# A hybrid decoder step on one core: the state-space stage rebuilt, unrolled, and packed on TensorE

## The diff under test

All loops of the stage are written out. TensorE's step becomes: the state update with its two matmuls on partitions 0 to 31 and 32 to 63; the local states; the gate projection; the product of the samples with their old states, four matmuls of 256 columns whose results lie on the four strips of 32 partitions of bank 2; the transposes of the next step, and one small matmul that puts a second copy of the sample tokens on partitions 32 to 63; then y, the two heads in turn. VectorE picks each token's own sequence out of bank 2 (`picked`, `ysamp`), and a matmul with `unstack` adds it to y.

The decays no longer go through GpSimd and TensorE. The cumulative sums are turned once, stored in DRAM (`act_d`), and a DMA per head spreads a row over 128 partitions (`spread`). The sample decays `dec` come once for all steps. GpSimd's loop goes; VectorE scales and adds the states in one operation. dt moves from the masked decays to `xdt`. Banks 4 and 5 alternate for the gate projection. VectorE's wait for the last store of `sfin` (L1741) goes.

In the diff, dedented, "..." stands for what is left out; removed lines are those of the loops above.

```diff
# SyncE queue
+def load_decay(c):
+    for h in range(2):
+        sp.dma_start(spread[h][:], act_d[2 * c + h:2 * c + h + 1, 0:T].broadcast_to([P, T])).then_inc(
+            bc_loaded[h], 16)
 for u in range(RING):
     if u == 2:
         sp.wait_ge(S["xtail_out"], 32)
         sp.wait_ge(S["xbc_ready"], XC + 2)
         load_state(0)
         load_state(1)
+        sp.wait_ge(S["dec_loaded"], 32)
+        load_decay(0)
     slot_used("z2", "pppp", 0, u)
     unit("gs", "pppp", 0, u)
 for c in range(KC):
...
+    if c + 1 < KC:
+        sp.wait_ge(S["exp_ready"], c + 1)
+        load_decay(c + 1)
+    sp.wait_ge(bank_free[2], use("ssd", 2, c))
     sp.dma_start(ssm_pd[:, c:c + 1].rearrange("p c n -> p (c n)"), sfin).then_inc(S["sf_out"], 16)
     for b in range(2):
         sp.wait_ge(bank_free[b], use("ssd", b, 2 * c + 1))
     sp.dma_start(s1_d[:, c:c + 1].rearrange("p c b n -> p (c b) n"), s0[:, c % 2]).then_inc(st_out[c % 2], 16)
     if c % 2 == 1:
...
+        sp.wait_ge(bank_ready[5], use("ssd", 5, c // 2))
         u = c // 2
         unit(*(("gs", "pppp", 1, u) if u < RING else ("so", SO_UNITS, 0, u - RING)))
     if c + 2 < KC:
         sp.wait_ge(st_out[c % 2], 16 * (c // 2 + 1))
         load_state(c + 2)
...
# ScalarE, after the walk over "co"
 ac.wait_ge(S["w_arg"], 1)
 ac.activation(wend[:], wend[:], ACT.Exp).then_inc(S["w_exp"], 1)
+ac.wait_ge(S["acT_ready"], 1)
+ac.dma_start(act_d[:, 0:T], acT).then_inc(S["acT_out"], 16)
+ac.dma_start(act_d[:, T:T + NB], decT).then_inc(S["acT_out"], 16)
+ac.wait_ge(S["w_ready"], 1)
+ac.dma_start(wend[NS:2 * NS, 3], wend[0:NS, 3]).then_inc(S["wend_copied"], 16)
...
# ScalarE, the stage
...
+def turned_state(c):
+    for b in range(2):
+        ac.wait_ge(bank_ready[b], use("ssd", b, 2 * c))
+        ac.activation(s0T[:, 4 * b:4 * b + 4], bank[b][:].rearrange("p (b n) -> p b n", b=4),
+                      ACT.Copy).then_inc(bank_free[b], 1)
+ac.wait_ge(S["dec_loaded"], 32)
+ac.activation(dec, dec, ACT.Exp).then_inc(S["a_exp"], 1)
+turned_state(0)
+for c in range(KC):
+    if c:
+        ac.wait_ge(bank_ready[7], use("ssd", 7, c - 1))
+    for h in range(2):
+        ac.wait_ge(bc_loaded[h], 16 * (c + 1))
+        ins = ac.activation(cs[:, h], spread[h][:, P:T], ACT.Exp)
+    ins.then_inc(S["cs_exp"], 1)
+    ac.wait_ge(S["seg_ready"], c + 1)
+    ac.activation(mt[:, :, 0:NP], mt[:, :, 0:NP], ACT.Exp)
+    ac.activation(mt[0:NS, :, NP:T], mt[0:NS, :, NP:T], ACT.Exp).then_inc(S["exp_ready"], 1)
+    ac.wait_ge(bank_ready[2], use("ssd", 2, c))
+    if c:
+        ac.wait_ge(S["sf_out"], 16 * c)
+    ac.activation(s1T, bank[2][:, 0:P], ACT.Copy)
+    ac.activation(sfin, bank[2][:, P:2 * P], ACT.Copy).then_inc(bank_free[2], 1)
+    if c + 1 < KC:
+        turned_state(c + 1)
+    b = 4 + c % 2
+    ac.wait_ge(bank_ready[b], use("ssd", b, c // 2))
+    ac.wait_ge(S["y_done"], c + 1)
+    ac.activation(vb[:, c], bank[b][:, 0:T], ACT.Copy).then_inc(bank_free[b], 1)
...
# TensorE, after the cumulative sums
 for q, (lhs, rows) in enumerate(((ones[:], P), (ones[:], P), (blk[:], NS))):
     mm = nc.tensor.matmul(bank[7][0:rows, H * (3 + q):H * (4 + q)], lhs, dtA[0:rows, q], start=True, stop=True)
+pe.wait_ge(S["stack_ready"], 1)
+nc.tensor.matmul(bank[7][:, 6 * H:6 * H + NB], stack[0:NS], seqsel[:], start=True, stop=True)
+mm = nc.tensor.matmul(bank[7][:, 6 * H + NB:6 * H + NB + NS], stack[0:NS], ident[0:NS, 0:NS], start=True, stop=True)
 mm.then_inc(bank_ready[7], 1)
+fill("acT", 6)
+pe.wait_ge(bank_free[7], use("cum", 7))
+for q, (t0, rows) in enumerate(TOK):
+    nc.tensor.transpose(bank[6][0:H, t0:t0 + rows], nacum[0:rows, q], ident[0:rows, 0:rows])
+nc.tensor.transpose(bank[6][0:H, T:T + NS], seqsum[0:NS], ident[0:NS, 0:NS]).then_inc(bank_ready[6], 1)
 pe.wait_ge(S["sst_loaded"], 16)
...
# TensorE, the stage
+    pe.wait_ge(bank_free[6], use("ssd", 6, 2 * g) - 1)
+    for q, (t0, rows) in enumerate(TOK):
+        mm = nc.tensor.matmul(bank[6][0:rows, q * P:q * P + rows], xbcT[:, KC + g, t0:t0 + rows],
+                              xbcT[:, KC + G + g, t0:t0 + rows], start=True, stop=True)
+    mm.then_inc(bank_ready[6], 1)
+def group_tokens(g):
+    pe.wait_ge(bank_free[6], use("ssd", 6, 2 * g + 1) - 1)
+    for q in range(2):
+        nc.tensor.transpose(bank[6][:, q * P:(q + 1) * P], xbcT[:, KC + g, P * q:P * (q + 1)], ident[:])
+    nc.tensor.transpose(bank[6][0:NS, 2 * P:3 * P], xbcT[:, KC + g, NP:T], ident[:])
+    mm = nc.tensor.matmul(bank[6][NS:2 * NS, 2 * P:3 * P], xbcT[:, KC + g, NP:T], ident[:], start=True, stop=True)
+    mm.then_inc(bank_ready[6], 1)
+def to_tokens(c):
+    pe.wait_ge(bank_free[3], use("ssd", 3, c) - 1)
+    for q in range(2):
+        nc.tensor.transpose(bank[3][:, q * P:(q + 1) * P], xbcT[:, c, P * q:P * (q + 1)], ident[:])
+    nc.tensor.transpose(bank[3][0:NS, 2 * P:3 * P], xbcT[:, c, NP:T], ident[:])
+    mm = nc.tensor.matmul(bank[3][NS:2 * NS, 2 * P:3 * P], xbcT[:, c, NP:T], ident[:], start=True, stop=True)
+    mm.then_inc(bank_ready[3], 1)
+    pe.wait_ge(s0_loaded[c % 2], 16 * (c // 2 + 1))
+    for b in range(2):
+        pe.wait_ge(bank_free[b], use("ssd", b, 2 * c) - 1)
+        for n in range(4):
+            mm = nc.tensor.transpose(bank[b][:, n * P:(n + 1) * P], s0[:, c % 2, 4 * b + n], ident[:])
+        mm.then_inc(bank_ready[b], 1)
+def gate_columns(c, half):
+    for kk in range(8 * half, 8 * half + 8):
+        mm = nc.tensor.matmul(bank[4 + c % 2][:, 0:T], ring[:, c // 2 % RING, kk, c % 2 * P:(c % 2 + 1) * P],
+                              hT[:, kk], start=(kk == 0), stop=(kk == KC - 1))
+    return mm
+group_products(0)
+group_tokens(0)
+to_tokens(0)
+for c in range(KC):
+    g, k = c // 4, c % 4
+    pe.wait_ge(S["xw_ready"], c + 1)
+    pe.wait_ge(S["bexp_ready"], g + 1)
+    for r in range(2):
+        pe.wait_ge(bank_free[r], use("ssd", r, 2 * c + 1) - 1)
+        nc.tensor.matmul(bank[r][:], xw[NS * r:NS * (r + 1), 3], bexp[NS * r:NS * (r + 1)], start=True,
+                         stop=True).then_inc(bank_ready[r], 1)
+    pe.wait_ge(bank_free[2], use("ssd", 2, c) - 1)
+    nc.tensor.matmul(bank[2][:, 0:P], btok[:, 0], xw[:, 0], start=True, stop=True)
+    nc.tensor.matmul(bank[2][:, P:2 * P], xw[:, 1], btok[:, 0], start=True, stop=False)
+    nc.tensor.matmul(bank[2][:, P:2 * P], xw[:, 2], btok[:, 1], start=False, stop=True).then_inc(bank_ready[2], 1)
+    if k % 2 == 0:
+        pe.wait_ge(slot_loaded[c // 2 % RING], 16 * (ring0["gs"] + c // 8 + 1))
+    pe.wait_ge(bank_free[4 + c % 2], use("ssd", 4 + c % 2, c // 2) - 1)
+    gate_columns(c, 0)
+    gate_columns(c, 1).then_inc(bank_ready[4 + c % 2], 1)
+    pe.wait_ge(S["cs_ready"], c + 1)
+    pe.wait_ge(bank_free[2], use("ssd", 2, c))
+    for h in range(2):
+        for r in range(2):
+            q = 2 * h + r
+            mm = nc.tensor.matmul(bank[2][NS * q:NS * (q + 1), 2 * P:2 * P + 4 * HD], cs[:, h, P:P + NS],
+                                  s0T[:, 4 * r:4 * r + 4, HD * h:HD * (h + 1)], start=True, stop=True)
+    mm.then_inc(S["samp_ready"], 1)
+    if c + 1 < KC:
+        to_tokens(c + 1)
+    if k == 2 and g + 1 < G:
+        group_products(g + 1)
+    if k == 3 and g + 1 < G:
+        group_tokens(g + 1)
+    pe.wait_ge(S["m_ready"], c + 1)
+    pe.wait_ge(S["ysamp_ready"], c + 1)
+    pe.wait_ge(bank_free[7], use("ssd", 7, c) - 1)
+    hcs = [slice(HD * h, HD * (h + 1)) for h in range(2)]
+    for h, hc in enumerate(hcs):
+        nc.tensor.matmul(bank[7][hc, 0:P], xdt[:, 0, hc], mt[:, h, 0:P], start=True, stop=True)
+    for h, hc in enumerate(hcs):
+        nc.tensor.matmul(bank[7][hc, P:NP], xdt[:, 1, hc], mt[:, h, P:NP], start=True, stop=False)
+    for h, hc in enumerate(hcs):
+        nc.tensor.matmul(bank[7][hc, P:NP], s1T[:, hc], cs[:, h, 0:P], start=False, stop=True)
+    for h, hc in enumerate(hcs):
+        nc.tensor.matmul(bank[7][hc, NP:T], xdt[0:NS, 2, hc], mt[0:NS, h, NP:T], start=True, stop=False)
+    for h, hc in enumerate(hcs):
+        mm = nc.tensor.matmul(bank[7][hc, NP:T], ysamp[hc], unstack[hc], start=False, stop=True)
+    mm.then_inc(bank_ready[7], 1)
...
# VectorE, after the cumulative sums
...
+dve.mark(ve.tensor_scalar(nacum[:, 0:2], cum[:, 0:2], -1.0, None, ALU.mult))
+dve.mark(ve.tensor_scalar(nacum[0:NS, 2], cum[0:NS, 2], -1.0, None, ALU.mult))
+dve.mark(ve.tensor_copy(seqsum[0:NS], cum[0:NS, 5]))
+dve.mark(ve.tensor_copy(unstack[:], bank[7][:, 6 * H + NB:6 * H + NB + NS]))
+for q in range(4):
+    rows = slice(NS * q, NS * (q + 1))
+    at = 6 * H + 4 * (q % 2)
+    dve.mark(ve.tensor_copy(seqpart[rows], bank[7][rows, at:at + 4]))
+dve.wait(ve)
+dve.mark(ve.tensor_tensor(wend[:, 0], cum[:, 3], nacum[:, 0], ALU.add))
+dve.mark(ve.tensor_tensor(wend[:, 2], cum[:, 4], nacum[:, 1], ALU.add))
+dve.link(ve, ve.tensor_tensor(wend[0:NS, 3], cum[0:NS, 5], nacum[0:NS, 2], ALU.add))
 dve.link(ve, ve.tensor_tensor(wend[:, 1], wend[:, 0], cum[:, 4], ALU.add))
 ve.sem_inc(S["w_arg"], 1)
 ve.sem_inc(bank_free[7], 1)
+take("acT", 6)
```

(98 more changed lines are left out.)

232 lines of the change are left out of this document (26 added, 206 removed).

## The computation

```python
acum = jnp.cumsum(dt * a.astype(f32), axis=2)
seg = acum[:, :, :, None] - acum[:, :, None, :]
decay = jnp.exp(jnp.where(causal, seg, -jnp.inf))
cb = jnp.einsum('bcign,bcjgn->bcijg', cm, bm)
m = cb[..., None] * decay * dt[:, :, None]
y = jnp.einsum('bcijgk,bcjgkp->bcigkp', m, x)
w_end = jnp.exp(acum[:, :, -1:] - acum) * dt
local = jnp.einsum('bclgn,bclgk,bclgkp->bcgkpn', bm, w_end, x)
# s <- chunk_decay * s + local over the chunks (prompt: 2 of 128; sample: one of 4 per sequence)
y = y + jnp.einsum('bclgn,bcgkpn->bclgkp', cm, s_prev) * jnp.exp(acum)[..., None]
```

## The kernel as it stood

| what | us |
|---|---|
| median of 3 runs | 2333.31 (2328.95 to 2348.52) |
| the profiled execution, its own time | 2325.97 |
| its span | 2324.2 |
| TensorE busy | 2075.9 (89%) |
| VectorE, ScalarE, GpSimd busy | 664.5, 332.3, 86.0 |
| state-space stage, first to last matmul | 354.5 |
| mean granted TensorE clock | 0.923 |

### Profiler output for the unedited kernel

The page is one execution under the profiler, slowest core; times in us unless marked ns, Lnnn a source line. Parts: engine busy times, 40 slices in busy tenths (PEclk is TensorE's granted clock), DMA queues, the critical chain, the costliest instruction groups (busy, mean ns, idle before and its releaser), DMA issues.

```text
span 2324.2 us, 33799 instructions
## 1 busy us (share of the span) xinstructions
PE 2075.9 (89%) x13361; PEld 1554.1 (67%) x13361; DVE 664.5 (29%) x1662; ACT 332.3 (14%) x795; POOL 86.0 (4%) x147
## 2 busy tenths in 40 slices
...
GB/s 238 344 327 173 190 197 196 151 226 158 245 114 208 155 130 123 144 160 85 93 82 123 95 74 219 145 141 185 202 207 288 427 427 428 426 428 427 425 422 147
DMA packets 327647, 521.54 MB, mean 224 GB/s; under 512 B 14861, under 2 KB 304453, under 8 KB 308549
## 3 DMA queue, kind: packets, MB, share of 16 engines
...
...
## 4 chain that ended last, share of the span: by engine, by line
PE 76%; DMA 14%; SPq 4%; DVE 3%; issue 1%; ACT 1%; ACTq 0%; DVEq 0%; POOL 0%; POOLq 0%
PE bank L1060 46%; DMA ring<-in_w_exp_down 7%; PE bank L1231 6%; DMA ring<-in_w_exp_up 5%; PE bank L1350 5%; SPq L386 4%; PE bank L1362 3%; PE bank L1067 2%; PE bank L1261 2%; PE bank L1082 1%; PE bank L1247 1%; PE bank L1217 1%; PE bank L1223 1%; DMA ring<-in_w_ada 1%; DMA ring<-in_w_exp_gate 1%
## 5 line engine op out<-in xcount | busy, mean ns | idle before, releaser
L1060 PE MATMUL bank<-hT,ring 128*128 128x288 f32 x2816 | 693.3, 408 | 3.1 <-DVE hT L1500 3.1
L1060 PEld LDWEIGHTS bank<-hT,ring 128*128 128x128 f32 x2816 | 535.1, 191 | 155.0 <-issue 9.7
L1060 PE MATMUL bank<-work,ring 128*128 128x288 f32 x1536 | 378.7, 408 | 3.9 <-DVEq L1758 2.4
L1060 PEld LDWEIGHTS bank<-work,ring 128*128 128x128 f32 x1536 | 291.3, 191 | 87.4 <-issue 3.4
L1350 PE MATMUL bank<-ring,hT 128*64 128x128 f32 x4096 | 240.8, 276 | 48.0 <-DMA ring<-in_w_exp_gate 23.0
L1350 PEld LDWEIGHTS bank<-ring,hT 128*64 128x64 f32 x4096 | 227.1, 139 | 74.1 <-issue 45.7
L1362 PE MATMUL bank<-ring,work 128*64 128x512 f32 x512 | 133.5, 670 | 54.0 <-DMA ring<-in_w_exp_down 53.2
L1067 PE MATMUL bank<-ring,work 128*9 128x256 f32 x1536 | 111.2, 440 | 27.8 <-DMA ring<-in_w_ada 24.7
L1231 PE MATMUL bank<-hT,ring 128*128 128x288 f32 x512 | 135.5, 425 | 0.0
L711 ACT ACTIVATE work<-bank 9x256 f32<-9x256 f32 x192 | 71.9, 375 | 430.4 <-PE bank L1067 428.6
L1362 PEld LDWEIGHTS bank<-ring,work 128*64 128x64 f32 x512 | 38.4, 151 | 127.4 <-issue 68.4
...
## 6 DMA issues: line engine op xcount, KB each, us to landing
ring<-in_w_in SPq DMA_DIRECT2D x52, 2048.0 KB, 8.9
ring<-in_w_ada SPq DMA_DIRECT2D x48, 2048.0 KB, 10.8
ring<-in_w_exp_gate SPq DMA_DIRECT2D x32, 2048.0 KB, 17.0
ring<-in_w_exp_up SPq DMA_DIRECT2D x32, 2048.0 KB, 16.9
ring<-in_w_exp_down SPq DMA_DIRECT2D x32, 2048.0 KB, 17.8
ring<-in_w_conf_out SPq DMA_DIRECT2D x8, 2048.0 KB, 11.4
ring<-in_w_ssd_out SPq DMA_DIRECT2D x8, 2048.0 KB, 8.8
ring<-in_w_o SPq DMA_DIRECT2D x8, 2048.0 KB, 8.4
```

The source lines that it names most:

```text
L1060: mm = nc.tensor.matmul(bank[b][:, 0:T], ring[:, s, kk, j * P:(j + 1) * P], rhs[:, kk], start=(kk == 0), stop=(kk == KC - 1))
```

## A guess before measuring

TensorE's program bounds the stage: 4.9 start + 16 x 13.6 steps + 4.5 groups + 20 clock = 247 us against 354.5; with +4 for the sums, 2222.5 profiled; median 7.3 above, 2230, range 2190 to 2290.

## Timing with the edit

Run time went down by 5.7%.

The changed kernel takes 2204.67 us (2198.83 to 2206.52, 4 runs) against 2334.88 (2328.95 to 2348.52, 4 runs) before: a ratio of 0.943, 95% interval 0.9385 to 0.9476. The profiled execution took 2203.45 (span 2201.7), 122.5 less than the one before.

The account below looks back on a forecast made before the run.

Parts of the forecast that it names:

- the forecast's own 2210 to 2260: Range in us of the forecast case itself, given chance 0.60, inside the wider range 2190 to 2290.
- first rival: All overlaps and the clock holds: 20 us less, 2210; at the lower bounds throughout 2194; chance 0.12.
- What bounds the stage: The stage lasts as long as TensorE's program, busy 350.1 of 354.5 us, until another engine takes over.
- The step: TensorE's step at full clock falls from 17.64 to 13.6 us, bounds 12.7 and 17.1.
- wait ahead of y: TensorE's wait for VectorE's picking and reducing, 1.4 to 1.6 us, 1.47 covered by transposes; taken as 0.1.
- The high bounds: Times without overlap or with drains: state update 1.89, samples' product 2.1, y 2.5 us.
- The cover: Gate projection hides VectorE's 7.3 us from y to `cs_ready`; TensorE asks after 9.8, slack 2.5 us.
- The queues: SyncE's row loads land in 2 to 8 us, hidden; state loads behind the weights have some 3 us of slack.
- The turn of the sums: TensorE waits for VectorE to free bank 7, then turns four tiles: +4 us, bounds +2 and +7.
- The start: At the stage's start TensorE needs `xw_ready` before its first gate columns: about 4.9 us.
- The clock: Half-clock stretches of 3.4 us, each costing 1.7, in one of three steps or more: 20 us, bounds 0 and 60.
- The groups: Groups 1 to 3 cost 0.66 for products, 0.55 for tokens, 0.3 of wait: 1.5 us each, 4.5 together.

Follow-up runs that it names:

- three unpacked kernels: same_rows, one_strip and heads_apart, each undoing one packing of the changed kernel; profiled executions 2215.44, 2224.58 and 2222.74 us.
- same_rows: Changed kernel with both state-update matmuls reading partitions 0 to 31; profiled execution 2215.44 us, ratio 0.9541 to the kernel before.
- one_strip: Changed kernel with all four samples' matmuls writing the first 32 partitions of bank 2 from the second step; profiled execution 2224.58 us, ratio 0.9575 to before.
- heads_apart: Changed kernel with the ten matmuls of y issued all of one head, then all of the other; profiled execution 2222.74 us, ratio 0.9578 to before.
- gate_late: Changed kernel with the whole gate projection moved behind the samples' product and transposes, ahead of y; profiled execution 2306.62 us, ratio 0.9896 to before.
- gate_halves: Changed kernel with only the second half of the gate projection moved behind the transposes, ahead of y; profiled execution 2233.88 us, ratio 0.9573 to before.

## Afterwards

### Why the prediction was right

- *What came.* The mechanism was right and the range held, but the time lies outside the forecast's own 2210 to 2260. The case that came is nearly the first rival's, all overlaps and the clock holds, which had a chance of 0.12.
- *What bounds the stage.* Right before and after. The three unpacked kernels show it best: what each adds to TensorE's program comes out in the time.
- *The step.* Forecast 13.6, measured 13.37. By terms: update 1.2 and 1.05; samples' product 0.6 and 0.57; transposes 1.47 and 1.84 (the eight of the states 1.02 in place of 0.87, the three of the tokens 0.48 in place of 0.38, the copy 0.34 in place of 0.22); wait ahead of y 0.1 and none; y 1.6 and 1.28. The high bounds (1.89, 2.1, 2.5) are what same_rows, one_strip and heads_apart measured, 1.91, 1.85 and 2.51.
- *The cover.* The gate projection does hide VectorE's way, and without it the time is back near that of before (gate_late). But the slack is 4.4 us and not 2.5, because VectorE's way from y to `cs` takes 5.3 us and not 7.3. I took each operation's time alone; issued one behind another they start sooner. The segments take 1.1 us in place of 1.8 (1127.14 to 1128.22), the scale-and-adds 2.1 in place of 2.7 (1128.75 to 1130.81, 0.27 each), `xdt` 0.5 in place of 0.7, and `cs` 0.5 in place of 0.6.
- *The queues.* Rows hidden: right, with 3.1 and 3.7 us. "Some 3 us of slack" for the state loads was right as well, and this is the slack that gate_halves used up; I had not seen it as the next limit.
- *The turn of the sums.* +4 forecast, +4.3 measured: 2.1 of wait, 0.6 for the extra matmuls, 0.6 for the four tiles, and 0.9 because the 24 small transposes ran at a clock of 0.50. *The start*: 4.9 forecast, 7.0 measured (1046.60 to 1053.62), because ScalarE's table load (1.3), which I had not counted, stands with the exponential of `dec` ahead of everything that VectorE does there, and TensorE's transposes of the states ran at the half clock (1.9 in place of 1.0).
- *The clock* is the term that was mis-sized: 20 us forecast, 5 measured, all of it in the first step. The 20 doesn't follow from its own reason either: one in three of 16 steps at 1.7 us is 9, and 20 would take twelve steps. With 9 the forecast would have been 2219. And the low stretch of 3.4 us that I went by was a short one: at a mean of 0.80 the kernel before was at the half clock for some 143 of 356.7 us, 8.9 per step. In the changed kernel, with 5.5 us between gate projections, it is low in no step but the first, and with transposes (7.4 us) or wide matmuls (7.4 and 9.2) added between them it isn't either; 64 instructions of 4 columns bring it down, and so do waits (gate_late, 0.83).
- The sum: 16 x 0.23 and 15 us of clock, less 2 at the start, make 17 of the 18 us by which the stage came out shorter (247 forecast, 228.6 measured). The groups (1.4 each and not 1.5) and the last step (no transposes, but 1.2 us of wait) give 1 more. The profiled execution is 2203.5 against the 2222.5 forecast for it, 19 off; the median is 25 off, since I put it 7.3 above the profiled execution, as before, and it lies 1.2 above.

Where did the 128 us go? 16 x (17.64 - 13.37) = 68 to less work on TensorE; 4 to the gap of the loop; 2 to the wait behind y; the rest, some 54, to the clock, an estimate by difference (the prediction had put 60 on it before, and 5 are left). Of the 68, packing is 54 by the three unpacked kernels, and the decays that left TensorE are 33 (2.07 per step, from the rows; no run puts them back); the samples' own product, the extra copy and slower transposes take 19 back.
